# A hybrid decoder step: the first and last feed-forward layers in two inner chunks, one plain and one by Strassen's identity

### Which function is being tuned?

```python
def swiglu_ffn(h, w_gate, w_up, w_down):
    return (jax.nn.silu(h @ w_gate) * (h @ w_up)) @ w_down

for i in range(DEPTH):       # DEPTH = 2; the mixer is a conv module for i = 0 and gated linear attention for i = 1
    x = x + 0.5 * swiglu_ffn(rms_norm(x, norm_ffn_pre[i]), ffn_w_gate[i, 0], ffn_w_up[i, 0], ffn_w_down[i, 0])
    h = rms_norm(x, norm_mix[i])
    ...
    x = x + y
    x = x + 0.5 * swiglu_ffn(rms_norm(x, norm_ffn_post[i]), ffn_w_gate[i, 1], ffn_w_up[i, 1], ffn_w_down[i, 1])
return rms_norm(x, norm_final), ...
```

### What was edited?

f00 and f11 both become layers of two chunks of 11 inner blocks: the first chunk is formed plainly from the ring, the second by Strassen's identity. The activation sums of the second chunk are formed from x (before the residual is added) by VectorE and ScalarE: those of the first pair of rows before, the others during the first down pass, whose order of output blocks becomes 0, 4, 1, 5, ... so that x is still whole. So f00 has no Strassen sums at the start, and f11 has two down passes in place of one. The history of the conv is loaded in two transfers, transposed in two groups between the plain products of f00, and its products run on VectorE in that chunk. The ring index is shifted for the odd number of slots; the last half blocks of f11 take the token factor rB before they are added.

```diff
+        def fast_ffn(index, layer, which, q, e, r, order, plain=0):
 
             s = FastStage()
+            s.plain = plain
+            if plain:
+                s.up = stage(2 * FC, 2 * FC)
+                s.h0, s.a0, s.p0 = count["h"], count["act"], count["prod"]
+                for name in ("h", "act", "prod"):
+                    count[name] += FC
             s.index, s.layer, s.which, s.q, s.e, s.r, s.order = index, layer, which, q, e, r, order
-            s.g0, s.n0, s.squares = 2 * FC * index, 4 * M * index, index - 1
+            s.g0, s.n0, s.squares = count["block"], 4 * M * index, index - 1
+            count["block"] += FC * (2 - plain)
+            count["unscaled"] += M * plain
+            s.unscaled = count["unscaled"]
             s.first, s.second = stage(0, M), stage(0, M)
             s.down = (s.first, s.second)
+            if plain:
+                s.odd = s.first.u0 % 2
+                s.start = (s.first.u0 + 4 + s.odd) % 4
+                s.base = (s.start + 2) % 4
             return s
 
-        f00 = fast_ffn(0, 0, 0, 0, 0, 0, (NATURAL, NATURAL))
+        def block_of(s, c, j):
+
+            return s.g0 + FC * (c - s.plain) + j
+
+        def down_pair(s, c, u):
+
+            if s.plain:
+                return (s.base + (u % 2 if s is f11 else u)) % 4 if c else (s.first.u0 + u) % 4
+            return (u + 2 - 2 * c) % 4
+
+        f00 = fast_ffn(0, 0, 0, 0, 0, 0, (PAIRED, NATURAL), plain=1)
+        LAST_STEP = 3
+        count["unit"] += LAST_STEP - 1
+        SHIFT_FROM, SHIFT = count["slot"], -count["slot"] % RING
+
...
-        f11 = ffn(1, 1, 5, 5, 8)
+        f11 = fast_ffn(3, 1, 1, 5, 5, 8, (PAIRED, NATURAL), plain=1)
...
-        def pe_ffn(pe, s):
+        def pe_plain(pe, s):
             u0, s0 = s.up.u0, s.up.s0
-            pe.wait_ge(evac, u0 - 2)
-            wide_products(pe, s0, [u0 % 4, (u0 + 1) % 4], xg_hi, xg_lo, (x_split, M * PLAIN[s.q]))
-            pe.wait_ge(evac, u0)
-            pe_stat(pe, s.e, (u0 + 3) % 4)
-            slot_products(pe, s0 + 2, (u0 + 2) % 4, xg_hi, xg_lo)
-            pe.wait_ge(s_nv, 3 * s.r + 1)
-            slot_products(pe, s0 + 3, (u0 + 3) % 4, xg_hi, xg_lo)
-            with pe.Fori(1, F // 2) as i:
+            if s is f00:
+                pe.wait_ge(evac, 2)
+                pe.wait_ge(s_xo, 2)
+                wide_products(pe, s0, [u0 % 4, (u0 + 1) % 4], xg_hi, xg_lo, (x_split, 0))
+
+                pe.wait_ge(s_diag, TT + 1)
+                bank = 2 * ((u0 + 3) % 4)
+                for t in range(TT):
+                    nc.tensor.matmul(ps[:, bank, t * P:(t + 1) * P], ones[:, :], rdiag[:, t, :], start=True, stop=True)
+                nc.tensor.matmul(ps[:, bank + 1, 0:NS], ones[:, :], rdiag[:, TT, 0:NS], start=True, stop=True).then_inc(
+                    s_stat, 1)
+                slot_products(pe, s0 + 2, (u0 + 2) % 4, xg_hi, xg_lo)
+                pe.wait_ge(s_r0, 1)
+                slot_products(pe, s0 + 3, (u0 + 3) % 4, xg_hi, xg_lo)
+                for j in range(4):
+                    if j < 2:
+                        history_transposes(pe, j, u0 + 1 + j)
+                    pe.wait_ge(evac, u0 + j + 1)
+                    if j in (1, 2):
+                        pe.wait_ge(c_tre, 2 * j)
+                    slot_products(pe, s0 + 4 + j, (u0 + j) % 4, xg_hi, xg_lo)
+            else:
+                pe.wait_ge(evac, u0 - 2)
+                wide_products(pe, s0, [u0 % 4, (u0 + 1) % 4], xg_hi, xg_lo, (x_split, M * PLAIN[s.q]))
+                pe.wait_ge(evac, u0)
+                pe_stat(pe, s.e, (u0 + 3) % 4)
+                slot_products(pe, s0 + 2, (u0 + 2) % 4, xg_hi, xg_lo)
+                pe.wait_ge(s_nv, 3 * s.r + 1)
+                slot_products(pe, s0 + 3, (u0 + 3) % 4, xg_hi, xg_lo)
+            with pe.Fori(2 if s is f00 else 1, 2 * FC // 4) as i:
                 for j in range(4):
                     pe.wait_ge(evac, u0 + j - 3 + 4 * i)
                     slot_products(pe, s0 + j, (u0 + j) % 4, xg_hi, xg_lo, i=i, per=4)
+            for j in range(2 * FC // 4 * 4, 2 * FC):
+                pe.wait_ge(evac, u0 + j - 3)
+                slot_products(pe, s0 + j, (u0 + j) % 4, xg_hi, xg_lo)
 
...
             for c in range(2):
                 u0 = s.down[c].u0
-                for j in range(FC):
-                    g = s.g0 + FC * c + j
+                if c < s.plain:
+                    pe_plain(pe, s)
+                for j in range(0 if c < s.plain else FC):
+                    g = block_of(s, c, j)
                     if j >= 2:
                         pe.wait_ge(p_out, 2 * (g - 2) + 2)
+                    elif s.plain:
+                        pe.wait_ge(evac, s.first.u0 + (7 + j if s.odd else 6 + 2 * j))
+                        pe.wait_ge(xc_low, late[-1])
                     elif c == 0:
                         pe.wait_ge(evac, u0 - 2 + 2 * j)
                     else:
                         pe.wait_ge(evac, s.first.u0 + 6 + 2 * j)
-                        if s is f00:
-                            pe.wait_ge(c_tre, M)
...
+            def plain_chunk():
+
+                s0, u0 = s.up.s0, s.up.u0
+
+                def next_high(n):
+                    if n < 2 * FC:
+                        high(act, s0 + n)
+                    else:
+                        act_narrow_high(act, s, 0, (n - 2 * FC) // 2, n % 2)
+
+                next_high(AHEAD)
+                if s is not f00:
+                    act_seed(act, s.r)
+                act.preload_act_table(ACT.Silu)
+                for j in range(FC):
+                    if j:
+                        next_high(2 * j + AHEAD)
+                    if s is f00 and j in (1, 2):
+                        act_history(act, j - 1, u0 + j)
+                    act.wait_ge(evac, u0 + 2 * j + 1)
+                    nc.scalar.activation(ta[:, j % 2, :], ta[:, j % 2, :], ACT.Silu).then_inc(a_done, 1)
+                    next_high(2 * j + 1 + AHEAD)
+                    act.wait_ge(h_prod, s.p0 + j + 1)
+                    nc.scalar.activation(fast_hi[j], tb[:, j % 2, :], ACT.Copy).then_inc(h_high, 1)
+                next_high(2 * FC + AHEAD)
+
...
+            def combination(i, late):
+                if s is f00:
+                    act.wait_ge(c_hs, 3 * M)
+                act_combo_scale(act, s.q, i, late, (w_done, s.up.s0 + 2 * FC))
+                act_combo_high(act, s.q, i, late)
+
             for c in range(2):
-                for j in range(FC):
-                    g = s.g0 + FC * c + j
+                if c < s.plain:
+                    plain_chunk()
+                    g = s.g0 - 1
+                    combination(0, 0)
+                    combination(0, 1)
+                for j in range(0 if c < s.plain else FC):
+                    g = block_of(s, c, j)
...
+                    if c < s.plain and u + 2 < M:
+                        combination(u // 2 + 1, u % 2)
+                    if c == 1 and s is f11:
+                        if u:
+                            token_squares(act, u - 1, FIRST + REST, u)
...
+            def plain_chunk():
+
+                s0, u0 = s.up.s0, s.up.u0
+
+                def next_low(n):
+                    if n < 2 * FC:
+                        low(dve, s0 + n)
+                    else:
+                        dve_narrow_low(dve, s, 0, (n - 2 * FC) // 2, n % 2)
+
+                next_low(AHEAD)
+                if s is f00:
+                    bank = 2 * ((u0 + 3) % 4)
+                    dve.wait_ge(s_stat, 1)
+                    nc.vector.tensor_scalar(rB[:, 0:SEQ], ps[:, bank, :], float(D), None, ALU.mult)
+                    nc.vector.tensor_scalar(rB[:, SEQ:T], ps[:, bank + 1, 0:NS], float(D), None, ALU.mult).then_inc(
+                        s_r0, 1)
+                    dve.wait_ge(s_r0, 1)
+                else:
+                    dve_rsqrt(dve, s.r, (u0 + 3) % 4, (s_stat, s.e + 1))
+                for j in range(FC):
+                    p, pair = j % 2, (u0 + 2 * j) % 4
+                    dve.wait_ge(w_done, s0 + 2 * j + 1)
+                    nc.vector.tensor_tensor(halves(ta[:, p, :]), bank_pair(pair), halves(rB[:, :]),
+                                            ALU.mult).then_inc(evac, 1)
+                    if j:
+                        next_low(2 * j + AHEAD)
+                    dve.wait_ge(w_done, s0 + 2 * j + 2)
+                    nc.vector.tensor_tensor(halves(tb[:, p, :]), bank_pair((pair + 1) % 4), halves(rB[:, :]),
+                                            ALU.mult).then_inc(evac, 1)
+                    next_low(2 * j + 1 + AHEAD)
+                    dve.wait_ge(a_done, s.a0 + j + 1)
+                    dve.wait_ge(evac, u0 + 2 * j + 2)
+                    nc.vector.tensor_tensor(tb[:, p, :], ta[:, p, :], tb[:, p, :], ALU.mult).then_inc(h_prod, 1)
+                    dve.wait_ge(h_high, s.h0 + j + 1)
+                    nc.vector.tensor_tensor(fast_lo[j], tb[:, p, :], fast_hi[j].bitcast(F32),
```

(190 more changed lines are left out.)

291 lines of the change are left out of this document (82 added, 209 removed).

### What did one profiled run look like?

How to read it: one execution, slowest core, us unless ns; L and a number is a source line. 1 busy time by engine, 2 the same in 40 slices (tenths; PEclk the granted TensorE clock), 3 DMA queues, 4 the chain that set the end, 5 groups by cost and what they waited for, 6 DMA issues and landing times.

```text
span 2059.4 us, 37228 instructions
## 1 busy us (share of the span) xinstructions
PE 2000.1 (97%) x15581; PEld 1937.6 (94%) x15581; DVE 1375.4 (67%) x1931; ACT 851.5 (41%) x1371; POOL 102.0 (5%) x130
## 2 busy tenths in 40 slices
PE   5999999999898999999999999999999999999997
PEld 5999999997588999999999999999987999999997
DVE  6987997587678974896798479563556754444332
ACT  6552454232256641554555246332434343223222
POOL 2001000300000000000000000040000300000000
PEclk8999999999999999999999999999999999999999
DMA  3333233354322332333234233233323522323322
GB/s 110 100 104 114 72 97 94 88 150 127 84 77 69 96 112 74 103 101 97 70 93 119 77 94 102 82 95 82 88 62 116 154 87 88 92 82 91 95 85 80
DMA packets 353455, 195.75 MB, mean 95 GB/s; under 512 B 10300, under 2 KB 347422, under 8 KB 353292
## 3 DMA queue, kind: packets, MB, share of 16 engines
q1 hardware_dynamic: 346828, 185.10, 31.2%
q10 hardware_dynamic: 4560, 4.82, 0.8%
q0 software_dynamic: 1920, 3.73, 0.6%
HBM read 177.29 MB, written 8.05 MB: 90 GB/s over the span
## 4 chain that ended last, share of the span: by engine, by line
PE 90%; DVE 5%; ACT 2%; DMA 1%; issue 1%; SPq 0%; DVEq 0%; POOL 0%; ACTq 0%
PE ps L790 33%; PE ps L679 31%; PE ps L879 19%; PE ps L690 2%; PE ps L1623 1%; PE ps L1904 1%; PE ps L1632 1%; DVE w_lo L664 0%; DVE cv L2263 0%; DMA pin<-in_gla_onorm_g 0%; DVE odd_sum L2263 0%; DMA st<-in_state_gla 0%; PE ps L1747 0%; PE ps L1755 0%; DVE xc_lo L1084 0%
## 5 line engine op out<-in xcount | busy, mean ns | idle before, releaser
L679 PE MATMUL ps<-xg_hi,w_hi 128*128 128x272 f32 x1328 | 277.4, 290 | 1.1 <-DVE tb L2280 0.7
L679 PE MATMUL ps<-xg_lo,w_hi 128*128 128x272 f32 x1328 | 273.4, 287 | 0.0
L679 PE MATMUL ps<-xg_hi,w_lo 128*128 128x272 f32 x1328 | 273.2, 287 | 0.0
L654 ACT ACTIVATE w_hi<-w_raw 128x1024 fp32r<-128x1024 f32 (+1 forms) x125 | 130.1, 1042 | 202.6 <-DMA w_raw<-in_ffn_w_down 82.0
L679 PEld LDWEIGHTS ps<-xg_hi,w_hi 128*128 128x128 f32 x1328 | 207.7, 188 | 4.1 <-issue 1.6
L679 PEld LDWEIGHTS ps<-xg_lo,w_hi 128*128 128x128 f32 x1328 | 208.3, 188 | 0.0
L679 PEld LDWEIGHTS ps<-xg_hi,w_lo 128*128 128x128 f32 x1328 | 207.6, 189 | 0.0
L664 DVE TENSOR_TENSOR w_lo<-w_raw,w_hi 128x1024 fp32r<-128x1024 f32 (+1 forms) x125 | 162.1, 1297 | 54.2 <-ACT w_hi L654 54.1
L939 ACT ACTIVATE tb<-ps 128x272 f32<-128x272 f32 x132 | 52.2, 396 | 211.0 <-PE ps L790 210.9
L1176 DVE TENSOR_TENSOR ns<-ps,rB 128x544 f32<-128x544 f32 x48 | 34.7, 722 | 110.3 <-PE ps L879 110.3
L679 PE MATMUL ps<-h_hi,w_hi 128*128 128x272 f32 x500 | 103.9, 289 | 0.6 <-DVE x L2556 0.6
(11 more groups left out here) (462 smaller groups left out, 5893.8 us busy)
## 6 DMA issues: line engine op xcount, KB each, us to landing
w1a_raw<-in_ffn_w_gate SPq DMA_DIRECT2D x33, 512.0 KB, 3.8
w0a_raw<-in_ffn_w_gate SPq DMA_DIRECT2D x33, 512.0 KB, 3.8
w_raw<-in_gla_w_in SPq DMA_DIRECT2D x25, 512.0 KB, 3.6
w_raw<-in_conv_w_pw SPq DMA_DIRECT2D x24, 512.0 KB, 4.2
w_raw<-in_ffn_w_gate SPq DMA_DIRECT2D x22, 512.0 KB, 3.6
w_raw<-in_ffn_w_up SPq DMA_DIRECT2D x22, 512.0 KB, 3.7
w1b_raw<-in_ffn_w_up SPq DMA_DIRECT2D x33, 256.0 KB, 3.4
w0u_raw<-in_ffn_w_up SPq DMA_DIRECT2D x33, 256.0 KB, 3.0
```

The lines of the kernel that those rows point to most:

```text
L654: nc.scalar.activation(w_hi[n % RING][:, 0:nk, 0:P], w_raw[n % RING][:, 0:nk, 0:P], ACT.Copy).then_inc(w_high, 1)
L679: last = nc.tensor.matmul(ps[:, 2 * pair + c, 0:HALF], w[r][:, k, 0:P], a[:, k0 + k, c * HALF:(c + 1) * HALF], start=(k0 + k == 0 and w is ...
```

### How long did it take before?

| | before |
|---|---|
| median of 3 runs | 2061.24 us (2059.21 to 2062.49) |
| profiled execution, its own time | 2061.18 us |
| its span | 2059.4 us |
| mean granted TensorE clock | 0.988 |
| PE busy | 2000.1 us (97%) |
| VectorE, ScalarE busy | 1375.4 us (67%), 851.5 us (41%) |
| chain that ended last | PE 90%, DVE 5%, ACT 2%, DMA 1%, issue 1% |

### What was expected?

The prediction took TensorE to bound both layers, with the matmuls cancelling and stalls deciding. It took 7 us off for f00 and 14.6 for f11: 2061.2 - 7 - 14.6, about 2040 us, range 2030 to 2051.

### What happened to the run time?

Change in run time: -1.1%.

| | before | after |
|---|---|---|
| median | 2061.22 us (2059.21 to 2062.49, 4 runs) | 2036.9 us (2035.52 to 2038.93, 4 runs) |
| ratio, 95% interval | | 0.9885 (0.9871 to 0.9898) |
| profiled span | 2059.4 us | 2035.0 us |
| PE busy | 2000.1 us, 15581 matmuls | 1995.0 us, 15581 matmuls |
| VectorE, ScalarE busy | 1375.4, 851.5 us | 1405.9, 867.6 us |

What follows compares the result with a forecast made beforehand.

Steps and rivals of the forecast that it cites:

- The matmuls cancel, so the outcome rests on stalls: Both layers: f11 loses 132 matmuls, about 16.6 us, f00 gains as many and pays the same; stalls decide.
- The last layer's 132 matmuls are worth 16.6 us: f11: it loses 11 x 12 = 132 matmuls, about 16.6 us, which come nearly whole.
- 2 us are given back in the last layer: f11: the extra scaling and the handovers take 2 us back from the 16.6 us.
- The plain start has its first 96 matmuls done by 32 us, and the first down pass begins about 4 us earlier: f00's start: 96 matmuls done by about 32 us, the other 960 take 121 us, first down pass near 155 us.
- 816 products start only at 50 us, so 108 were strung over 30 us: Old f00's first chunk: 816 of 924 matmuls start at 50.17 us; operand sums and splits strung 108, 13.6 us, over 30 us.
- The history costs 4.03 us of waiting and 7 us between the blocks: f00's first down pass: it loses 4.03 us of waiting for the history's load and about 7 us between blocks.
- The first layer ends 7 us earlier: f00: ends about 7 us earlier, with a little paid for transposes and the handover to the down pass.
- The sums hide under the first down pass: f11: the second chunk's sums fit under the 66 us down pass.
- The feared opposite: Start drags to 50 us, boundaries wait about 6 us: f00 loses some 15, f11 keeps about 9, 2067 us; slower 0.06.

### Why was the prediction right?

The forecast was 2040 us, 2030 to 2051; measured 2036.9 us, ratio 0.9885 (0.9871 to 0.9898). The main cause of the 24.3 us is the first layer's start. Of the time to the end of its first chunk, 39.9 us were not undisturbed products, since operand sums on VectorE and ScalarE spread the first block over 30 us; with the plain start, which TensorE runs without a gap, it is 20.0 us. The conv history, moved out of the first down pass, gives 5.5 us more. The matmuls that one layer gains and the other loses nearly cancel, 15 us each. In sum the first layer ends 10.0 us earlier (19.9 and 5.5 saved, 15.4 paid) and the last layer is 14.7 us shorter.

- *The matmuls cancel, so the outcome rests on stalls.* Right. Both kernels have 15581 matmuls. The last layer saves 14.9 us of up products; the first layer's first chunk has 15.4 us more of them (96 + 960 in 131.9 us, where 924 of a Strassen chunk take 116.5).
- *The last layer's 132 matmuls are worth 16.6 us.* A little too much. That was 132 at the Strassen step of 0.126 us, but the exchange is 1056 plain ones at 0.1245 us for 924 at 0.1261: 131.4 - 116.5 = 14.9 us.
- *2 us are given back in the last layer.* Nearly: its new chunk boundary costs nothing (66.28 us for the first down pass and 116.53 us for the chunk behind it are undisturbed lengths), and its down passes together are 0.9 us shorter than the one of before, 136.6 against 137.6 us, since a wait of 1.8 us before the last output block, for an addition and a weight split on VectorE, is gone. From the last down product to the end it takes 11.0 us in place of 9.9: the second half's addition now starts 0.9 us after its products end, behind the first half's row factors and scaling on VectorE, and has two steps in place of one. Net 14.7 us for the layer against 14.6 forecast, a sum in which two errors cancel.
- *The plain start has its first 96 matmuls done by 32 us, and the first down pass begins about 4 us earlier.* The direction was right; the size was 6.5 us. The 96 were done at 29.43 us and the pass began at 151.85 us, before at 158.34. Two of these 6.5 us are the load of the history; 4.5 are the start: the old one held 39.9 us that were not products (156.4 us to the end of the chunk, less 116.5), the new one 20.0, and 15.4 go to the extra products. That the old start waited mainly for operands, and not for the clock, is shown: with 18 useless matmuls in its waits the granted clock was 1.00 in place of 0.60 from 20 to 38 us, and the second block still began at 49.0 us, before at 50.2, where a start slow by its clock would have ended 8 us earlier. From the first block's last operand to the second block it took about 2.2 us less, which is what the low clock cost. (The whole time, 2061.92 against 2061.14 us, shows none of it: the 1.2 us went again in a longer wait for the load of the history and products at a lower clock behind it.) The Trainium skill, in TensorE: Matmul & The Clock Gate, Part 1, says that the default state is throttled and that activity releases the throttle; the trace agrees, 0.60 with TensorE busy 8.10 of 18 us and 1.00 with it busy all 18. By that rule alone the low clock could pass for the cause of the slow start; here it follows from the waiting and adds about 2.2 us to it.
- *816 products start only at 50 us, so 108 were strung over 30 us.* A misreading: 84 ran before, the first block. The other 24 are missing from the row of 816 because the chain of waits left TensorE for the load of the history while they ran.
- *The history costs 4.03 us of waiting and 7 us between the blocks.* This step was mis-sized: 5.5 us by the trace, 1.98 of idling, 1.7 of transposes in a pass that took 68.0 us for 66.3 us of matmuls, and 1.8 in the first block behind the pass, which waited for the history's products on VectorE. With the history left out of the old kernel the time fell by 4.9 us (ratio 0.9978, 0.9969 to 0.9988), not 11. The row of 4.03 us is the whole flight of a load, half of it under products; and the 7 us came from the end of a chain that had already gone over to the next chunk.
- *The first layer ends 7 us earlier.* It was 10.0 us (400.95 against 410.97 us): 4.5 of the start, 2.0 and 3.5 of the history. With the first layer's change alone the kernel took 2049.7 against 2061.29 us. The forecast had 4 us up to the first down pass, where it was 6.5, and 7 us behind that, where it was 3.5; a charge for transposes and for the handover made 11 into 7. Of the transposes 1.6 us are there, inside the 6.5, and the handover costs none. So the 7 us came this near by errors that cancel in part, and that is luck.
- *The sums hide under the first down pass.* Right in both layers: passes of 66.28 us, undisturbed ones being 66.29.

The feared opposite, a plain start that also drags to 50 us and 6 us of waiting at each new boundary, had no part: after its first product TensorE has no wait in the first chunk, and both boundaries are bare.

What stays open: how the start's waits divide among weight sums, activation sums and token factors, which no run separated.

### What carries over to other kernels?

A faster algorithm pays least where its preparation has nothing to hide under; put the plain form there, and the fast one where the preparation fits under work already running, even if the number of operations stays the same. A row of the chain of waits that names a load is that load's flight; what it costs an engine is that engine's own idle time before the instruction, here 1.98 of 4.03 us. Before a low granted clock is blamed, keep the engine busy in its waits and see whether the work behind them starts earlier; the whole time alone can hide what was gained, if a later wait takes it back.

### What did the runs show of the hardware?

The same stretch of the third layer's start, the 27 products after a gap of 3.1 us, ran at either clock level (0.5 is 1.2 GHz, 1.0 is 2.4 GHz). The stretches of the gap and of these products, first in the kernel after and then in the one with the first layer's change alone (us; busy time of TensorE, weight loads, VectorE, ScalarE and GpSimd with their instructions; granted clock; DMA share; GB/s):

```profile
998.40:1001.60 3.20, 0.07 (x2) 0.07 (x1) 2.34 (x4) 2.79 (x5) 0.00 (x0) 0.89 0.00 0
1001.60:1008.00 6.40, 6.40 (x28) 6.39 (x29) 5.68 (x8) 1.73 (x3) 0.00 (x0) 0.52 0.00 0
```

```profile
998.80:1001.90 3.10, 0.02 (x1) 0.00 (x0) 2.24 (x4) 2.70 (x5) 0.00 (x0) 1.00 0.00 0
1001.90:1005.60 3.70, 3.65 (x28) 3.68 (x29) 3.60 (x8) 1.82 (x3) 0.00 (x0) 1.00 0.00 0
```

After the same gap the clock fell to 0.52 in one and stayed at 1.00 in the other, 2.7 us apart. In the other profiles the 27 products took 6.28 us (the kernel before), 3.63 (without the history) and 5.08 (18 useless matmuls at the start). The kernels before and after both had the low level there (6.28 and 6.39 us), so it has no part in the 24.3 us. Differences of that size between two kernels need not come from their code.

A float32 matmul of 512 columns took two records of 0.44 us, 0.88 us in all: 9 useless matmuls put into the old start took 7.96 us in 18 records. The Trainium skill, in FP8 and Floating Point Precision, TensorE Precision Notes, gives true FP32 four passes through the array; the trace agrees in sum: 0.1245 us for one pass of 272 columns is 0.234 us for 512, and 0.88 us is 3.8 of these.

The step of a 272-column matmul with its own weight block is 0.1245 us in the plain chunks, 0.1255 in down passes and 0.1261 in Strassen chunks, the same in all runs; the cause of the difference was not tried.
